# A seven-product projection kernel: operand sums moved to VectorE, S5 angle sums to ScalarE, S5 steps 25 half products apart

**Trace summary.** How to read it: one execution, slowest core, us unless ns; L and a number is a source line. 1 busy time by engine, 2 the same in 40 slices (tenths; PEclk the granted TensorE clock), 3 DMA queues, 4 the chain that set the end, 5 groups by cost and what they waited for, 6 DMA issues and landing times.

```text
span 2475.6 us, 33916 instructions
## 1 busy us (share of the span) xinstructions
PE 2263.5 (91%) x13339; PEld 1306.8 (53%) x13339; DVE 843.2 (34%) x1319; ACT 417.7 (17%) x747; POOL 516.2 (21%) x646
## 2 busy tenths in 40 slices
PE   8899999999999999899988888889888888889888
PEld 4377768887566646545444444444444444444443
DVE  5799984346544331411111111111111111111114
ACT  3222262214222223000000000000000000000002
POOL 6476523332222110111111111111101111111110
PEclk9899999999999999999999999999999999999999
DMA  5287869875212245899999999999999999999998
GB/s 177 51 171 151 169 133 210 180 159 147 84 38 78 91 166 205 344 422 426 425 425 427 426 424 427 427 425 426 428 424 427 427 426 424 427 426 425 425 426 358
DMA packets 236938, 759.79 MB, mean 307 GB/s; under 512 B 35928, under 2 KB 173468, under 8 KB 193084
## 3 DMA queue, kind: packets, MB, share of 16 engines
q1 hardware_dynamic: 173464, 710.29, 71.8%
q0 software_dynamic: 54016, 42.00, 9.5%
q10 hardware_dynamic: 9380, 6.40, 0.8%
HBM read 753.23 MB, written 47.19 MB: 323 GB/s over the span
## 4 chain that ended last, share of the span: by engine, by line
PE 46%; DMA 41%; DVE 10%; issue 2%; POOL 1%; ACT 1%; ACTq 0%; DVEq 0%; SPq 0%; POOLq 0%
DMA big<-in_moe_w 40%; PE ps L2985 12%; PE ps L2640 8%; PE ps L2707 6%; DVE big L1535 4%; PE ps L3016 4%; PE ps L2862 2%; PE ps L2609 2%; PE ps L2782 1%; PE ps L3001 1%; PE ps L2767 1%; DVE big L1666 1%; DVE big L1667 1%; PE ps L3026 1%; PE ps L2655 1%
## 5 line engine op out<-in xcount | busy, mean ns | idle before, releaser
L2985 PE MATMUL ps<-big 128*64 128x384 f32 x4096 | 693.0, 493 | 103.2 <-DMA big<-in_moe_w 91.7
L2985 PEld LDWEIGHTS ps<-big 128*64 128x64 f32 x4096 | 306.7, 138 | 495.9 <-issue 310.1
L3016 PE MATMUL ps<-big 128*64 128x512 f32 x1536 | 383.8, 653 | 57.1 <-DVE big L2334 57.1
L2640 PE MATMUL ps<-big 128*128 128x256 f32 x1792 | 398.0, 383 | 3.2 <-ACT wo_more L1144 3.2
L2640 PEld LDWEIGHTS ps<-big 128*128 128x128 f32 x1792 | 341.8, 192 | 63.7 <-issue 13.5
L2330 DVE TENSOR_SCALAR big<-ps,scal 128x384 f32<-128x384 f32 x64 | 39.6, 618 | 693.0 <-PE ps L2985 693.0
L3016 PEld LDWEIGHTS ps<-big 128*64 128x64 f32 x1536 | 124.9, 149 | 269.0 <-issue 237.9
L2339 DVE SCALAR_TENSOR_TENSOR big<-ps,scal,big 128x512 f32<-128x512 f32 x128 | 90.2, 746 | 396.4 <-PE ps L3016 396.4
L1045 POOL COPY scal<-slots 128x3 f32 (+1 forms) x64 | 12.0, 188 | 910.6 <-DVE big L2339 892.3
L1459 ACT ACTIVATE big<-ps,scal 128x384 f32<-128x384 f32 x64 | 37.2, 581 | 795.4 <-PE ps L2985 766.4
L2707 PE MATMUL ps<-big 128*128 128x512 f32 x320 | 154.2, 611 | 0.9 <-ACT big L1228 0.7
(11 more groups left out here) (441 smaller groups left out, 2009.3 us busy)
## 6 DMA issues: line engine op xcount, KB each, us to landing
big<-in_moe_w SPq DMA_DIRECT2D x187, 3072.0 KB, 38.7
big<-in_w_in SPq DMA_DIRECT2D x96, 512.0 KB, 5.1
big<-in_w_in POOLq DMA_DIRECT2D x32, 512.0 KB, 6.9
big<-in_moe_w SPq DMA_DIRECT2D x6, 1536.0 KB, 9.6
big<-big POOLq DMA_DIRECT2D x16, 512.0 KB, 5.3
big<-in_w_out SPq DMA_DIRECT2D x8, 1024.0 KB, 5.4
big<-y_rows SPq DMA_DIRECT2D x8, 1024.0 KB, 27.2
big<-in_x SPq DMA_DIRECT2D x4, 1024.0 KB, 8.5
```

What stands on the lines that cost most here:

```text
L2640: last = nc.tensor.matmul(o, w[:, k, :], side[:, k, :], start=(k == 0 and b in (0, 1, 5)), stop=(k == 7), skip_group_check=True)
L2985: last = nc.tensor.matmul(ps[2 + w][B * g:B * g + B, 0:FF], xT[k][:, j, B * g:B * g + B], W13[k][w][:, NJ * g + j, :], start=(j == 0), sto ...
L3016: last = nc.tensor.matmul(ps[5 + q][B * g:B * g + B, :], hid[k][:, m, :], W2[k][:, m, 512 * n:512 * n + 512], start=(m == 0), stop=(m == F ...
```

**Starting point.**

| | before |
|---|---|
| median of 3, us | 2477.33 |
| lowest and highest, us | 2473.21, 2480.72 |
| profiled execution's own time, us | 2477.33 |
| its span, us | 2475.6 |
| mean granted TensorE clock, share of full speed | 0.971 |
| busy, TensorE / VectorE / GpSimd / ScalarE, us | 2263.5 / 843.2 / 516.2 / 417.7 |
| HBM rate over the span, GB/s | 323 |

**Task.**

```python
h = rms_norm(x, norm_mix[l])                    # 512 x 2048
proj = h @ w_in[l]                              # seven-product slabs for the later columns
u_s5, x_lru, g_lru, p_rw, z_ssd, xbc_ssd, dt_ssd = _split(proj, ...)

def s5_mixer(u, lam_re, lam_im, b_re, b_im, ...):
    dt = jnp.exp(log_dt)[:, None]
    mag = jnp.exp(lr * dt)
    abar_re, abar_im = mag * jnp.cos(li * dt), mag * jnp.sin(li * dt)
    q_re = ((abar_re - 1.0) * lr + abar_im * li) / den
    q_im = (abar_im * lr - (abar_re - 1.0) * li) / den
    bbar_re = q_re[..., None] * br - q_im[..., None] * bi
    bbar_im = q_re[..., None] * bi + q_im[..., None] * br
    bu_re = jnp.einsum('bsgh,gnh->bsgn', ug, bbar_re)
    bu_im = jnp.einsum('bsgh,gnh->bsgn', ug, bbar_im)
    _, _, st_re, st_im = lax.associative_scan(_complex_affine_combine, (a_re, a_im, bu_re, bu_im), axis=1)
    ...
```

**Patch.** The token sums T1, T2 and T4 move from GpSimd to VectorE: T1 and T2 right after VectorE's part of the transposed input, T4 after the S5 parameters. T3 stays on GpSimd and is made after the first slab's `sum4` and `sum3` are given out. GpSimd lays out Gin before it does the first two wraps. The sum of the fine and coarse angles leaves GpSimd's `wrap` and becomes 16 activations of 32 columns on ScalarE (`angles`), each with one coarse value as its bias. The S5 steps lie 25 half products (k-steps) apart in place of 24, and the places of angles, wraps, tables, and of the stages that follow S5 move accordingly.

```diff
--- before.py
+++ after.py
@@ -98,7 +98,7 @@
 PA, PB = param_rows()
 
 
-MS, LDT, S5COL, SPA, LRDT, PHASE1, PHASE2, BBAR, SP_ = range(4, 13)
+MS, LDT, TS1, TS2, S5COL, SPA, LRDT, PHASE1, PHASE2, BBAR, SP_, TS4 = range(4, 16)
 MU_LORA = 72
 
 
@@ -482,6 +482,7 @@
 
 
         wrap_ok, WRAP = tr_used_act, 4
+        angle_ok, ANGLE = s5a_ok, 4
         s1_in, s2_in, s3_in = xg_in[0], xg_in[1], y_out[0]
         s4_ok, S4_OK = ldt_in, 16
         FADD = 16 * NF
@@ -527,7 +528,7 @@
         lora_high = XBC[0:LW + LA, 7, :]
 
         ssd_in = [big[:, 84 + j, :] for j in range(4)] + [wk[:, j, :] for j in range(4, 8)]
-        S5_EVERY = 24
+        S5_EVERY = 25
         U_LRU, U_GLU, U_RMS5, U_RMSL = 0, 8, 12, 13
 
         S5_COS, S5_SIN = s5v[:, 4, :], s5v[:, 5, :]
@@ -846,33 +847,14 @@
             g.settle()
 
             sub = ALU.subtract
-            pool.wait_ge(tr_used, 4 * (NTT - 1))
-            pool.wait_ge(tr_used_act, 4)
-            nc.gpsimd.tensor_tensor(T1, B11, B12, sub)
-            nc.gpsimd.tensor_tensor(T2, B12, B22, sub).then_inc(side_ok, 1)
-            pool.wait_ge(side_ok, SIDES + 1)
-            nc.gpsimd.tensor_tensor(T2, T2, B11, sub)
-            nc.gpsimd.tensor_tensor(T4, B22, T1, ALU.add).then_inc(side_ok, 1)
-            pool.wait_ge(side_ok, SIDES + 2)
-            nc.gpsimd.tensor_tensor(T4, T4, B21, sub).then_inc(side_ok, 1)
-
             def wrap(p):
                 cosT, sinT = (s5tab[:, 2 * (p % 2) + r, :] for r in range(2))
-                if p >= 2:
-                    pool.wait_ge(tab_used, p - 1)
-                g.do(nc.gpsimd.tensor_tensor(cosT.rearrange("p (a b) -> p a b", a=COARSE),
-                                             turns[:, p, FINE:].unsqueeze(2).to_broadcast([P, COARSE, FINE]),
-                                             turns[:, p, 0:FINE].unsqueeze(1).to_broadcast([P, COARSE, FINE]), ALU.add))
-                g.settle()
+                pool.wait_ge(angle_ok, ANGLE + p + 1)
                 g.do(nc.gpsimd.tensor_scalar(sinT, cosT, MAGIC, MAGIC, ALU.add, sub))
                 g.settle()
                 nc.gpsimd.tensor_tensor(sinT, cosT, sinT, sub).then_inc(wrap_ok, 1)
 
             pool.wait_ge(tr_ok, NTT * 4)
-            pool.wait_ge(setup_ok, PHASE1)
-            wrap(0)
-            wrap(1)
-            pool.wait_ge(wrap_ok, WRAP + 2)
             pool.wait_ge(setup_ok, BBAR)
             for r in range(2):
                 gv = Gin[r]
@@ -882,6 +864,9 @@
                         last = nc.gpsimd.tensor_copy(gv[64 * u:64 * u + 64, :, 32 * b + 16 * u:32 * b + 16 * u + 16],
                                                      bb[64 * u:64 * u + 64, :, b, :])
             last.then_inc(gin_ok, 1)
+            pool.wait_ge(gin_ok, 1)
+            wrap(0)
+            wrap(1)
 
             def triangle(c):
                 if c >= 2:
@@ -924,10 +909,12 @@
             sum1(0)
             wrap(3)
             sum2(0)
+            sum4(0)
+            sum3(0)
             pool.wait_ge(proj_ok, NT)
+            pool.wait_ge(setup_ok, TS2)
             nc.gpsimd.tensor_tensor(T3, B22, B12, sub).then_inc(side_ok, 1)
-            sum3(0)
-            sum4(0)
+            wrap_at = {(S5_EVERY * p - 96) // 8: p for p in range(4, NPAIR)}
             for f in range(NF):
                 for b in range(PB_):
                     if b == 0 and f:
@@ -952,9 +939,8 @@
                             sum3(f + 1)
                         if f in (Z_END + 1, Z_END + 2):
                             triangle(f - Z_END + 1)
-                    p, off = divmod(PB_ * f + b + 12, 3)
-                    if off == 0 and p < NPAIR:
-                        wrap(p)
+                    if PB_ * f + b in wrap_at:
+                        wrap(wrap_at[PB_ * f + b])
 
             def out_add(m):
 
@@ -1155,6 +1141,15 @@
             act.wait_ge(setup_ok, SPA)
             nc.scalar.activation(lsp[:, 1, :], lsp[:, 0, :], ACT.Exp, scale=-1.0).then_inc(s5a_ok, 1)
 
+            def angles(p):
+                cosT = s5tab[:, 2 * (p % 2), :]
+                if p >= 2:
+                    act.wait_ge(tab_used, p - 1)
+                for k in range(COARSE):
+                    last = nc.scalar.activation(cosT[:, FINE * k:FINE * k + FINE], turns[:, p, 0:FINE], ACT.Identity,
+                                                bias=turns[:, p, FINE + k:FINE + k + 1])
+                last.then_inc(angle_ok, 1)
+
             def table(p):
                 cosT, sinT = (s5tab[:, 2 * (p % 2) + r, :] for r in range(2))
                 act.wait_ge(wrap_ok, WRAP + p + 1)
@@ -1163,6 +1158,8 @@
                 nc.scalar.activation(sinT, sinT, ACT.Sin, scale=6.283185)
                 nc.scalar.activation(cosT, cosT, ACT.Sin, scale=-6.283185, bias=halfpi[:]).then_inc(tab_ok, 1)
 
+            angles(0)
+            angles(1)
             table(0)
             table(1)
 
@@ -1261,6 +1258,7 @@
                 if n == 1:
                     s5_setup()
                 if n in (3, 4):
+                    angles(n - 1)
                     table(n - 1)
 
             def lora_gates():
@@ -1273,26 +1271,30 @@
                     last = nc.scalar.activation(vtmp[:, q, :], V_[:, q, :], ACT.Copy, scale=A("rw_mu", 8 + q))
                 last.then_inc(vmu_ok, 1)
 
-            silu_at = {(6, 6): (0, 1), (7, 0): (2, 3), (9, 6): (4, 5), (10, 0): (6, 7)}
+            angles_at = {(S5_EVERY * p - 96) // 8: p for p in range(5, NPAIR)}
+            table_at = {(S5_EVERY * p - 96) // 8 + 2: p for p in range(4, NPAIR)}
+            silu_at = {(7, 2): (0, 1), (7, 3): (2, 3), (9, 6): (4, 5), (10, 0): (6, 7)}
+            angles(4)
             for f in range(NF):
                 for b in range(PB_):
                     take_product(f, b)
-                    p, off = divmod(PB_ * f + b + 11, 3)
-                    if off == 0 and 4 <= p < NPAIR:
-                        table(p)
-                    if (f, b) == (6, 0):
+                    if PB_ * f + b + 1 in angles_at:
+                        angles(angles_at[PB_ * f + b + 1])
+                    if PB_ * f + b in table_at:
+                        table(table_at[PB_ * f + b])
+                    if (f, b) == (6, 2):
                         s5_gelu()
-                    if (f, b) == (6, 2):
+                    if (f, b) == (6, 5):
                         lru_gates()
                         lru_root()
-                    if (f, b) == (6, 4):
+                    if (f, b) == (7, 0):
                         act.wait_ge(m2_ok, 1)
                         s5_glu()
-                    if (f, b) == (7, 1):
+                    if (f, b) == (7, 4):
                         lru_gelu()
-                    if (f, b) == (7, 2):
+                    if (f, b) == (7, 5):
                         rms(U_RMS5, wk2[:, 0, :])
-                    if (f, b) == (7, 5):
+                    if (f, b) == (8, 1):
                         rms(U_RMSL, wk2[:, 1, :])
                     if (f, b) == (9, 3):
                         ssd_small()
@@ -1518,6 +1520,12 @@
             dve.wait_ge(ldt_in, 16)
             v.tell(nc.vector.tensor_copy(prmC[0:16, :].rearrange("p (u n) -> p u n", u=2),
                                          ldt[:].unsqueeze(2).to_broadcast([NPAIR, 2, S5_N])), setup_ok, LDT)
+            dve.wait_ge(tr_used, 4 * (NTT - 1))
+            dve.wait_ge(tr_used_act, 4)
+            v.tell(nc.vector.tensor_tensor(T1, B11, B12, ALU.subtract), setup_ok, TS1)
+            v.do(nc.vector.tensor_tensor(T2, B12, B22, ALU.subtract))
+            v.settle()
+            v.tell(nc.vector.tensor_tensor(T2, T2, B11, ALU.subtract), setup_ok, TS2)
             dve.wait_ge(prm_tr, 2)
             nc.vector.tensor_copy(colA[:], ps[6][:, 0:128]).then_inc(prm_col, 1)
             dve.wait_ge(prm_col, 2)
@@ -1642,6 +1650,9 @@
             sc(lsp[:, 4, :], lsp[:, 0, :], 8.0)
             v.tell(nc.vector.tensor_scalar(lsp[:, 5, :], lsp[:, 0, :], -8.0, None, MUL), setup_ok, SP_)
             v.do(nc.vector.tensor_reduce(out=stacked[:], in_=ident[:].rearrange("p (g t) -> p t g", g=2), op=ADD, axis=AX))
+            op(T4, B22, T1, ADD)
+            v.settle()
+            v.tell(nc.vector.tensor_tensor(T4, T4, B21, SUB), setup_ok, TS4)
             v.settle()
             dve.wait_ge(gin_ok, 1)
 
@@ -2633,8 +2644,10 @@
                     pe.wait_ge(s4_ok, S4_OK + f + 1)
                 else:
                     pe.wait_ge(weight_in[b], WEIGHT_IN[b] + 16 * (f + 1))
-                if f == 0 and b in (1, 2, 4, 6):
-                    pe.wait_ge(side_ok, SIDES + {1: 1, 2: 2, 4: 4, 6: 4}[b])
+                if f == 0 and b in (1, 2, 6):
+                    pe.wait_ge(setup_ok, {1: TS1, 2: TS2, 6: TS4}[b])
+                if f == 0 and b == 4:
+                    pe.wait_ge(side_ok, SIDES + 1)
                 w, side, o = slot(f, b), sides[b], bank_of(f, b)
                 for k in range(8):
```

(10 more changed lines are left out.)

**Predicted.** Up to about 300 us TensorE's projection and slab products were taken as the bound, with gains only where TensorE idles: 9 us at the Gin wait plus 5 in the S5 stretch, 14 off 2477.3, nearly all passed on: 2464 us, range 2453 to 2475.

**After the run.** The kernel now needs 0.71% more time.

The kernel after takes 2494.95 us (median of 4, 2493.77 to 2498.82) beside 2476.83 us (median of 4) for the kernel before: a ratio of 1.0071, 95% interval 1.0056 to 1.0086. It is slower by about 18 us.

The account below looks back on a forecast made before the run.

Parts of the forecast that it names:

- The early wait: TensorE's 13.18 us stand for GpSimd's Gin copies, before the transposes at 72.78 us: 9 us of it counted as saved.
- VectorE's short S5 operations: Tiny operations before Gin, held up by GpSimd's 2048-element sums: 16 elements take 4.49 us beside a sum of 4.52.
- VectorE's chain to Bbar: VectorE's tiny S5 operations ahead of GpSimd's Gin copies: with GpSimd free of the sums, they end some 12 us earlier.
- ScalarE with its angle sums, tables 0 and 1 and bank copies: Before the next S5 transposes, ScalarE must finish both angle sums, 3.4 us per table, both tables and tile 1's copy.
- The S5 stretch: From 100 to 300 us TensorE idles 9.3 us, with VectorE busy for 190.48: 5 us counted as saved.
- The longer hand-over and the angle sums: In the S5 stretch, ScalarE-GpSimd hand-over and 3.4 us of angles before the next bank copy eat part of the gain.
- The angle sum of 1.54 us that leaves GpSimd: In the S5 stretch, each step loses this GpSimd sum, counted towards the 5 us gain.
- The way to the other side: ScalarE's waiting angle sums stall TensorE about 2 us at 12 steps: 24 lost against 9 won, about 2492 us; slower 0.07.
- Passing on: Stages after S5 get the same work earlier, so nearly all of the 14 us gain reaches the end.

**Why the prediction was wrong.**

**The outcome and its cause.** 2464 us was forecast, faster by 13; the kernel took 2494.95, slower by 18. The cause is an order on ScalarE: behind the same product it first made the angle sums of pair p + 1, which wait until VectorE has last read the table of pair p - 1, and then the table of pair p, which VectorE needs right after pair p - 1. So VectorE stood 4.0 to 4.7 us at ten of twelve pairs, 44.9 us in all between 100 and 320 us against 1.5 us before, and two tables in flight were of no use. The copies of TensorE's product banks stood behind both in ScalarE's stream, and TensorE waited 29.4 us for them, in eight waits. Swapping the two calls, with not one instruction more or less, took the kernel from 2494.95 to 2467.29 us and TensorE's waits for bank copies from 29.4 to 10.6 us.

It takes the order and the work together. With the angle sums back on GpSimd and the rest of the change as it is, the kernel took 2465.94 us; with only ScalarE's wait put back ahead of the table, and no work, 2469.31; with the angle sums on ScalarE behind the table, 2467.29; with wait and angle sums ahead of it, 2494.95.

The Trainium skill, "TensorE: Matmul & The Clock Gate", section "Step-by-step: what each phase is for", says that TensorE is the only engine that reorders, and that only for weight loads. The trace agrees for ScalarE: a table's Abs starts at 247.91 us, behind the last angle sum, though GpSimd had finished its input at 235.85.

**The early wait: right in its size, not in every part.** The forecast had TensorE's 13.18 us wait for Gin shorter by 9 us; it became a wait of 4.87 us, and the trace is 8.6 us ahead at the 64-column tile of the projection. That VectorE's short S5 operations were held up by GpSimd's 2048-element sums was right too: a 16-element operation fell from 4.49 to 0.17 us. VectorE's chain to Bbar was forecast to end 12 us sooner and ended 16.8 us sooner (at 50.40 instead of 67.17 us): 13.8 us were won up to the point where GpSimd's sums had ended (an operation pair that starts at 38.62 instead of 52.44 us), and 3.0 behind it, where the first two wraps no longer ran beside the chain. What then set the end was ScalarE with its angle sums, tables 0 and 1 and bank copies, as forecast, and one thing that the forecast did not name: ScalarE waited 5.1 and 2.1 us for GpSimd's wraps, which VectorE's sum T4 now ran beside. Two wrap operations took 2.58 and 3.96 us there, where the same ones take 1.27 and 1.92 us in the S5 stretch.

**The S5 stretch: the step that failed.** The forecast counted 5 of TensorE's 9.3 us of idle time between 100 and 300 us as saved. They became 30.75 us. On top of that the 128x256 product matmuls took 407.8 us in place of 398.0, with the granted clock of the stretch at 0.93 in place of 0.97 (0.50, the 1.2 GHz level, from 234.60 to 238.00 us, behind a wait of 5.7 us); with the calls swapped they took 398.8. Two parts of this step were wrong.

- The longer hand-over and the angle sums were priced as a small part taken off the gain: 3.4 us of work a table in front of the next bank copy. The size came out (16 activations took 3.50 us), in part by luck: it was made of sixteen times 0.21 us, the length of one activation, and each of the sixteen lasts 0.307 us, but they overlap and start 0.21 us apart. The place wasn't looked at. What counted was what stood behind the angle sums in ScalarE's stream, the next table above all, and what they waited for.
- The angle sum of 1.54 us that leaves GpSimd was taken as a gain in each step. It isn't one: with the order put right and the spacing of 25, the pairs start 13.6 us apart without this sum on GpSimd and 13.7 us with it (13.5 in the kernel before, at a spacing of 24). In the kernel before, this sum ran beside VectorE's operations that read TensorE's banks, and three of these took 1.89 us beside it, as they do without it.

**The way to the other side.** The forecast named angle sums that wait for VectorE's last use of the table and hold up the bank copies, 2 us at each of 12 steps, and had 2492 us for it, 3 us from the measured time. The wait and its victim were right: TensorE's waits were for bank copies, though eight of 3.7 us and not twelve of 2. What it lacked is why they were so long. The angle sums also held up the next table; VectorE came late by it, so that ScalarE waited 54.2 us for VectorE between 100 and 320 us. With the table moved ahead of the angle sums, that wait is 24.4 us, TensorE still waits 10.6 us for bank copies, and the kernel is faster than before. The mechanism as named alone, in the swapped kernel, is worth 10.6 us of waits and no net loss; that its sum met the measured time is luck. The chance of 0.07 was too low for a wait that could be read in the diff.

**Passing on.** That early and late shifts reach the end nearly whole was right: the experts' first product starts at 1011.5 us before, 1029.6 after and 1001.5 with the order swapped, and the spans are 2475.6, 2493.4 and 2463.0 us, so what follows takes 1464.1, 1463.8 and 1461.5 us. The balance of the kernel after is 8.6 us won up to the 64-column tile, about 28 us lost from there to the SSD part's cumulative sum (431.02 to 450.23 us, 19.2 us behind), and 17.8 us behind at the end of the trace. The 28 us are in the main the 21.5 us of added idle time and the 9.8 us by which the product matmuls took longer; together these are 31 us, so some 3 us were won beside them.

**What to carry to other kernels.**

When work moves to another engine, write down that engine's stream around its new place, with what each entry waits for and who waits for each. A wait for engine X must not stand in front of what X needs next; otherwise two buffers behave as one, even on an engine with little load (here it was 39% busy). What that costs depends on the work that then lies in each turn: the wait alone made 2469.31 us out of 2465.94, the wait with 3.5 us of work 2494.95. Give out the consumer's next input first, then refill the buffer after it.

A share of an engine that is freed counts only if it ran beside something that it slowed: look at the two timelines side by side before the freed time is put into the sum.

**What the runs showed of the hardware.**

In these traces GpSimd's sums slow VectorE or not by where VectorE's operands lie. From the timeline of the kernel before, 193 to 198 us:

```profile
192.80 1.55 POOL L863 TENSOR_TENSOR big<-big 128x512 f32<-128x512 f32 x1 [4.55 <-DVE big L1678]
193.58 1.89 DVE L1535 TENSOR_TENSOR big<-ps,big 128x512 f32<-128x512 f32 x3
...
196.10 2.37 DVE L1535 TENSOR_TENSOR big<-big 128x512 f32<-128x512 f32 x2
196.45 1.47 POOL L869 TENSOR_TENSOR big<-big 128x512 f32<-128x512 f32 x1
```

Three VectorE operations with one operand in TensorE's banks take 1.89 us beside GpSimd's work. Two with both operands in SBUF take 2.37 us beside a GpSimd sum; where none runs, such a two take 1.29 us:

```profile
274.81 1.29 DVE L1535 TENSOR_TENSOR big<-big 128x512 f32<-128x512 f32 x2
```

The Trainium skill, "SBUF — State Buffer", section "SBUF: two separate sides", says that GpSimd and VectorE operations with two SBUF inputs share a port pair by an exclusive lock held for the whole instruction. The trace agrees: the 16-element operation beside a 4.52 us sum took 4.49 us. In the same trace a 16-element operation with only one SBUF input (43.42 us, TENSOR_SCALAR) took 4.38 us beside the next sum, of 4.54 us, so two inputs are not needed for it. The removed angle sum was of the harmless kind, GpSimd's early token sums of the harmful one.

Short activations pack closely on ScalarE: 16 of 32 columns, 307 ns each by their mean, took 3.50 us together, one start every 0.21 us.
